# Splitting the 512-token crossbar transposes of a decoder-layer kernel, moving one tile of its last stage, and reordering its opening loads

## The chip, the cores and the metric

The kernel runs on the eight cores of one Trainium2 chip (trn2). Each core takes two of the sixteen sequences, 4096 tokens, and the cores exchange nothing. The metric is the device time in microseconds of the slowest core; lower is better.

## The reference, cut to what matters

One decoder layer on x (16, 2048, 1024), with a half-step feed-forward block on either side of a mixer:

```python
x = x + 0.5 * swiglu(rmsnorm(x, ffn1_norm), ffn1_w_gate, ffn1_w_up, ffn1_w_down)   # hidden width 2816
h = rmsnorm(x, mix_norm)
proj = h @ w_in                      # q_lat 384, kv_lat 256, k_rope 32, xc, gB, gC 1024 each, gates 2048
q = rope(head_norm(rmsnorm(q_lat) @ w_uq)); k, v from rmsnorm(kv_lat) @ w_uk, w_uv   # 8 heads of 96 / 64
y_a = causal_block_attention(q, k, v) @ w_proj_attn
y_b = (gB * conv3(gC * xc)) @ w_proj_conv                    # causal, depthwise, width 3
x = x + (sigmoid(gA) * y_a + sigmoid(gB_) * y_b) @ w_out
x = x + 0.5 * swiglu(rmsnorm(x, ffn2_norm), ffn2_w_gate, ffn2_w_up, ffn2_w_down)
```

swiglu is (silu(h @ w_gate) * (h @ w_up)) @ w_down.

## The kernel before, in words

**Tiling.** A core's 4096 tokens are 32 tiles of 128 (`NTILE`), or 8 groups of 512 (`G`, `NG`). All matmuls are bf16. Three stages follow one another: the first feed-forward block, `ffn(0, 100.0)`; the mixer, a loop over g = 0..7 of `qkv`, `attn`, `conv`, `merge`, `outp`; and the second feed-forward block, `ffn(1, 20000.0)`, called the last stage here. x after the first block (`x1_d`), the normalized input of the mixer (`hm_d`, bf16), x after the mixer (`x2_d`) and the normalized input of the last stage (`h2_d`, bf16) go through HBM.

**A feed-forward block** runs over `NSB` = 4 super blocks s of 1024 tokens, each of two groups j. For s it needs the transposed inputs `hT` of its two groups (three buffers, group g in number g % 3). Then for c = 0..21 it loads one piece `gu` of the gate and up weights (7 buffers; 1 MB of f32 in `ws_d`, cast to bf16 by the load, in the first two super blocks; a bf16 copy in `w1_d` afterwards) and runs 16 matmuls for j = 0 and 16 for j = 1 (L1010), the Silu (L1014) and the product (L1016). The down projection (L1037) is 44 matmuls for each of 8 tiles. The weights `wd` stay in SBUF and come in six pieces in s = 0.

**Where hT comes from.** In the first block, groups 0 and 1 are normalized and transposed on TensorE (function `first`, L959), their eight x tiles loaded by L948; the later groups are transposed by a crossbar DMA of 128 tokens each (L982). In the last stage one crossbar DMA of 512 tokens makes a whole group (L987), and in the mixer one makes `hM` for `qkv`, `conv` and `merge` (L1095).

**The mixer's weights** arrive as pieces of 128 x 1024 bf16 in a ring of eight buffers `rng` (L857, called through `w2load`). `dmm` (L1246) uses one piece for eight matmuls, or a half piece for four; `outp` (L1313) uses four pieces for each half of the output columns. `outp` also loads x1 (L1310), stores x2 (L1319) and h2 (L1336).

**Queues.** Every load and store without a cast, and every crossbar transpose, is issued by SyncE (SP), which takes its instructions in order. Loads with a cast (`wload("pool", ...)`, L847) and the w1 loads (L997) are issued by GpSimd (POOL), again in order with its arithmetic.

**What sets the order.** `Sched` is a planner that runs when the program is built. Each operation has an engine, a modelled cost, a key (lower goes first) and dependences through `Dep` objects: a tile's writer, its readers, and every other tile that overlaps it in SBUF. `order()` plays the program forward; when an engine is free it takes the ready operation of lowest key. The result is a fixed order for each engine. `after=[...]` adds dependences by hand. For a DMA the dependence means its landing. Operations that name the same DMA semaphore also follow one another: the second is issued after the first has landed. `marks2[56 + c]` is the last product of `conv(7)` for channel block c, and holds back the first seven gu pieces of the last stage. `xls[t]` is the load of x tile t in the opening; `xls[4]` and later wait for `xls[t - 2]`.

**SBUF places around the change** (kB above `R0`). In the mixer: hM[0] 22 to 30, qg 30 to 33, SQ 33 to 36, rec 36 to 38, ltT 38 to 40.5, qf 40.5 to 42.5, kf 42.5 to 44.5, QT[0] 44.5 to 52.5 (the queries of even groups), KT[0] 52.5 to 60.5. In the last stage, by `ffn_tiles(2, 0, (28, 36, U + 50), 44, U, 50, U + 58)`: gu 0 to 28, hT[0] 28 to 36, hT[1] 36 to 44, sg 44 to 50, wd 50 to 94, hT[2] at U + 50, which is also the place of hM[1]. rec is written and read by DVE in every head of `attn` (L1228 to L1233), so hT[1] waits for the end of attn(7).

Of the kernel before, what the change touches and what calls it, by code (L numbers as in the profile page):

```python
# [22 lines left out]
G = 512  # L23
TPG = G // 128
# [21 lines left out]
NGU = 7  # L46
# [457 lines left out]
def c_mm(*cols):  # L504
    return sum(max(n, 60) / 2400.0 + 0.0025 for n in cols)
# [18 lines left out]
def build_program():  # L524
# [13 lines left out]
    hm_d = nc.dram_tensor("hm", [TOK, D], BF16, kind="Internal").ap()  # L538
    h2_d = nc.dram_tensor("h2", [TOK, D], BF16, kind="Internal").ap()
# [3 lines left out]
    sc = Sched(nc)  # L543
# [27 lines left out]
    par, mk = sb("par_sb", [128, NPK], F32)  # L571
    d_par = mk()
    sinT, mk = sb("sinT", [128, NTILE, 16], F32)
    d_sin = mk()
    cosT, mk = sb("cosT", [128, NTILE, 16], F32)
    d_cos = mk()
    r16, mk = sb("r16", [128, 16], F32)
    d_r16 = [mk("0"), mk("1")]
    trib, mk = sb("trib", [128, 128], BF16)
    d_tri = mk()  # L580
    gG, mk = sb("gG", [128, 96], F32)
    d_gG = mk()
    gain2, mk = sb("gain2", [128, D], F32)
    d_gain2 = mk()
    negM, mk = sb("negM", [128, 1], F32)
    d_negM = mk()
    mh, mk = sb("mh", [128, 16], F32)
    d_mh = mk()
    hb, mk = sb("hb", [128, 16], F32)
    d_hb = mk()  # L590
    gt4, mk = sb("gt4", [128, 8], F32)
    d_gt4 = mk()
    carry, mk = sb("carry", [128, 8, 2], F32)
    d_carry = [mk(f"{c}", c * 8, c * 8 + 8) for c in range(8)]
    NST = 8
    st_ss, mk = sb("st_ss", [128, NST], F32)
    d_ss = [mk(f"{i}", 4 * i, 4 * i + 4) for i in range(NST)]
    st_rr, mk = sb("st_rr", [128, NST], F32)
# [6 lines left out]
    def ffn_tiles(n, p_gu, p_hT, p_sg, p_act, p_wd, p_xr):  # L605
        F = {}
        F["gu"], F["d_gu"] = [], []
        for i in range(NGU):
            at(p_gu + 4 * i)
            t, mk = sb(f"gu{n}_{i}", [128, 2, 8, 128], BF16)  # L610
            F["gu"].append(t)
            F["d_gu"].append(mk())
        F["hT"], F["d_hT"] = [], []
        for i in range(3):
            at(p_hT[i])
            t, mk = sb(f"hT{n}_{i}", [128, 8, G], BF16)
            F["hT"].append(t)
            F["d_hT"].append([mk(f"_{tt}") for tt in range(TPG)])
        at(p_sg)
        F["sg"], F["d_sg"] = [], []  # L620
        for i in range(3):
            t, mk = sb(f"sg{n}_{i}", [128, G], F32)
            F["sg"].append(t)
            F["d_sg"].append(mk())
        at(p_act)
        F["actT"], mk = sb(f"actT{n}", [128, 2, NFC, G], BF16)
        F["d_act"] = [[mk(f"{c}_{j}", j * NFC * 1024 + c * 1024, j * NFC * 1024 + c * 1024 + 1024) for j in range(2)] for c in range(NFC)]
        at(p_wd)
        F["wd"], mk = sb(f"wd{n}", [128, NFC, 1024], BF16)
        F["d_wd"] = [mk(f"{k}", k * 2048, k * 2048 + 2048) for k in range(NFC)]  # L630
        at(p_xr)
        F["xr"], F["d_xr"] = [], []
        for i in range(3):
            t, mk = sb(f"xr{n}_{i}", [128, D], F32)
            F["xr"].append(t)
            F["d_xr"].append([mk("a", 0, 2048), mk("b", 2048, 4096)])
        return F

    U = 99.75
# [21 lines left out]
    gain1, mk = sb("gain1", [128, D], F32)  # L661
    d_gain1 = mk()

    FF.append(ffn_tiles(2, 0, (28, 36, U + 50), 44, U, 50, U + 58))


    at(0)
# [32 lines left out]
    for i in range(2):  # L700
        at((22, U + 50)[i])
        t, mk = sb(f"hM{i}", [128, 8, G], BF16)
        hM.append(t)
        d_hM.append(mk())
    at(30)
    qg, mk = sb("qg", [128, 768], F32)
    d_qg = mk()
# [132 lines left out]
    def dma(eng, sem, fn, byt, reads=(), writes=(), after=(), key=None, tr=False):  # L840
        cost = 0.6 if eng == "pool" else 1.4 if tr else 0.5
        return op(eng, fn, cost, reads, writes, key=key, sem=sem, byt=byt, after=after, lat=1.0 if tr else 0.0)

    def wload(eng, sem, name, dst, wr, lo=0, hi=None, key=None, after=()):
        o, f = OFF[name]
        hi = f if hi is None else hi
        return dma(eng, sem, lambda e: e.dma_start(out=dst, in_=ws_d[:, o + lo:o + hi]), 128 * (hi - lo) * 4,  # L847
                   writes=wr, key=key, after=after)
# [80 lines left out]
    def ffn(f, base):  # L929
# [10 lines left out]
        def key(v):  # L940
            sc.key = base + v
# [23 lines left out]
        for s in range(NSB):  # L965
            k0 = s * 1000.0
            for j in range(2):
                g = 2 * s + j
                sl = g % 3
                if f == 0:  # L970
                    for tt in range(TPG):
                        t = g * TPG + tt
                        key(k0 - 50 + j * 4 + tt)
                        if g < 2:
                            first(t)
                            continue
                        i = nxt("xin", NXI)
                        dma("sp", f"xin{i}", lambda e, t=t, i=i: e.dma_start(
                            out=xin[i][:], in_=x_d[t * 128:(t + 1) * 128, :]), 524288, writes=[d_xin[i]],
                            after=[marks[16]] if s == 1 else [])  # L980
                        norm(xin[i], d_xin[i], gain0, d_gain0, xn[i], d_xn[i])
                        dma("sp", f"xn{i}", lambda e, sl=sl, tt=tt, i=i: e.dma_start_transpose(  # L982
                            out=hT[sl][:, :, tt * 128:(tt + 1) * 128], in_=xn[i][:]), 400000, tr=True,
                            reads=[d_xn[i]], writes=[d_hT[sl][tt]])
                else:
                    key(k0 - 50 + j * 4)
                    dma("sp", f"h2T{sl}", lambda e, g=g, sl=sl: e.dma_start_transpose(  # L987
                        out=hT[sl][:], in_=h2_d[g * G:(g + 1) * G, :]), 1600000, tr=True,
                        reads=d_h2[g * TPG:(g + 1) * TPG], writes=d_hT[sl])
            for c in range(NFC):  # L990
                key(k0 + c * 10)
                i = nxt("gu", NGU)
                flat = gu[i][:].rearrange("p a k m -> p (a k m)")
                if s < 2:
                    wload("pool", f"gu{f}{i}", f"{f}gu{c}", flat, [d_gu[i]], after=[] if s or c >= NGU else [marks2[56 + c]] if f else [xls[c + 1]] if c else [])
                else:
                    dma("pool", f"gu{f}{i}", lambda e, c=c, flat=flat: e.dma_start(out=flat, in_=w1_d[f, c]), 524288,  # L997
                        reads=[d_w1[f][c]], writes=[d_gu[i]])
# [91 lines left out]
    def qkv(g):  # L1090
# [1 line left out]
        kb = MB + g * 100 - 160 if g else LB + 250  # L1092
        sq, lat_banks = g // GPS, (6, 4) if g == 0 else (6,)
        sc.key = kb - 10
        dma("sp", f"hM{sl}", lambda e: e.dma_start_transpose(out=hM[sl][:], in_=hm_d[g * G:(g + 1) * G, :]), 1600000, tr=True,  # L1095
            reads=d_hm[g * TPG:(g + 1) * TPG], writes=[d_hM[sl]])
        for tt in range(TPG):
            p = tt % 2
            t = g * TPG + tt
# [7 lines left out]
            for b_, d_, n0, n1 in ((A, dA, 0, 384), (B, dB, 384, 672)):  # L1107
                op("pe", [lambda e, k=k, tsl=tsl, b_=b_, n0=n0, n1=n1: e.matmul(b_()[:, 0:n1 - n0], lhsT=hM[sl][:, k, tsl], rhs=wl[:, k, n0:n1],  # L1108
                                                                              start=(k == 0), stop=(k == 7)) for k in range(8)],
                   c_mm(*[n1 - n0] * 8), [d_wl, d_hM[sl]], [d_], after=sc.users(d_ltT[p]))  # L1110

            op("dve", lambda e, A=A: e.tensor_copy(out=latn[:, 0:384], in_=A()[:, 0:384]), c_dve(384), [dA], [d_latn])
            op("dve", lambda e, B=B: e.tensor_copy(out=latn[:, 384:640], in_=B()[:, 0:256]), c_dve(256), [dB, d_latn], [d_latn])
# [259 lines left out]
```

How the kernel before makes its waits and increments, by code:

```python
        def run(e, lst):  # L339
            for it in lst:
                if it[0] == 0:
                    e.wait_ge(it[1], it[2])
                    continue
                o, h = it[1], it[2]
                if o.sem:
                    for f in o.fns:
                        f(e).then_inc(h, 16)
                else:
                    for f in o.fns[:-1]:
                        f(e)
                    o.fns[-1](e).then_inc(h, 1)
```

## Time and profile before

| what | us |
|---|---|
| runs of the kernel, median (lowest to highest of 3) | 3145.55 (3143.01 to 3426.92) |
| the profiled execution's own time | 3150.46 |
| its span on the slowest core, core 5 | 3148.9 |
| spans of the eight cores | 3130.3 to 3148.9 |
| TensorE busy with matmuls in the span | 3044.8 |

The span runs from the first to the last instruction of the core; the execution's own time is 1.6 us longer. Starts in the profile are counted from the span's beginning. An engine name with a q (SPq) is its queue of DMA issues.

### The profile page before, as it was taken

The page shows a single profiled execution, that of the slowest core. Times are in us where ns is not written, and L with a number is a line of the kernel's source. Part 1 is how long each engine was busy: PE and PEld are TensorE (multiplying, and loading weights), DVE is VectorE, ACT ScalarE, POOL GpSimd, SP SyncE. Part 2 cuts the span into 40 slices and gives each one's busy share as a digit, 9 for nine tenths or more (in the row PEclk, how much of TensorE's full clock was granted, in tenths as well). Part 3 has the DMA queues.
Part 4 walks back from the last instruction along what each step waited for, and adds up shares of the span by engine and source line. Part 5 has one row for each costly group of instructions (what it writes and reads, how often), then busy time and mean ns, then how long its engine had stood idle before and what let it go on. Part 6 is the DMA issues. An engine that isn't in the chain of part 4 may idle for free.

```text
span 3148.9 us, 44202 instructions; the slowest of 8 cores (3130.3 to 3148.9 us)
## 1 busy us (share of the span) xinstructions
PE 3044.8 (97%) x14464; PEld 1405.7 (45%) x14464; DVE 1097.7 (35%) x1605; ACT 1006.5 (32%) x1798; POOL 745.2 (24%) x1415
## 2 busy tenths in 40 slices
PE   7999999999999999999999999976999999999999
PEld 3444444444444444444444444432444444444444
DVE  4232132232247473635664736241221121111121
ACT  2112121121124557476436384851210110110110
POOL 2111011111055462625453626210110000000000
PEclk9999999999999999999999999988999999999999
DMA  8986757997454573746584837498686574223212
GB/s 162 170 218 148 185 158 150 170 227 154 97 150 135 141 200 105 193 115 163 151 217 129 218 104 206 101 146 126 149 173 162 121 161 121 73 95 107 74 54 87
DMA packets 345006, 457.51 MB, mean 145 GB/s; under 512 B 198992, under 2 KB 207440, under 8 KB 343376
## 3 DMA queue, kind: packets, MB, share of 16 engines
q1 hardware_dynamic: 306768, 310.69, 37.7%
q0 software_dynamic: 31680, 120.93, 21.2%
q10 hardware_dynamic: 6336, 23.07, 1.9%
q8 instruction: 123, 2.02, 0.3%
q14 instruction: 99, 0.81, 0.1%
HBM read 394.10 MB, written 107.28 MB: 159 GB/s over the span
## 4 chain that ended last, share of the span: by engine, by line
PE 89%; DVE 3%; POOL 2%; issue 2%; SPq 2%; DMA 1%; ACT 1%; DVEq 0%; POOLq 0%; ACTq 0%
PE pb L1010 38%; PE pb L1037 19%; PE pb L1246 18%; PE pb L1213 4%; PE pb L1222 3%; PE pb L1313 3%; PE pb L1108 2%; SPq L987 2%; DMA rng<-w 1%; PE pb L1147 1%; PE pb L1151 1%; DVE zb L1270 1%; POOL rK L1178 1%; DMA xin<-x 0%; ACT pt L1217 0%
## 5 line engine op out<-in xcount | busy, mean ns | idle before, releaser
L1010 PE MATMUL pb<-hT,gu 128*128 128x512 bf16 x5632 | 1222.0, 380 | 2.7 <-DMA hT<-xn 2.4
L1010 PEld LDWEIGHTS pb<-hT,gu 128*128 128x128 bf16 x5632 | 551.5, 98 | 669.1 <-issue 7.5
L1246 PE MATMUL pb<-hM,rng 128*128 128x512 bf16 x2560 | 584.5, 380 | 51.8 <-DMA rng<-w 46.8
L1014 ACT ACTIVATE sg<-pb 128x512 f32<-128x512 f32 x352 | 210.5, 598 | 1278.9 <-PE pb L1010 1251.6
L1037 PE MATMUL pb<-wd,actT 128*128 128x512 bf16 x2816 | 609.7, 379 | 0.0
L1016 DVE TENSOR_TENSOR actT<-sg,pb 128x512 bf16<-128x512 f32 x352 | 242.0, 688 | 936.2 <-PE pb L1010 908.7
L1217 ACT ACTIVATE pt<-pb,negM,rK 128x512 bf16<-128x512 f32 (+3 forms) x640 | 407.0, 719 | 61.8 <-PE pb L1213 53.2
L1037 PEld LDWEIGHTS pb<-wd,actT 128*128 128x128 bf16 x2816 | 275.6, 98 | 331.8
L1246 PEld LDWEIGHTS pb<-hM,rng 128*128 128x128 bf16 x2560 | 249.0, 98 | 348.5 <-issue 58.7
L1041 DVE SCALAR_TENSOR_TENSOR xr<-pb,xr 128x512 f32<-128x512 f32 x128 | 88.2, 691 | 363.5 <-PE pb L1037 348.6
L997 POOL DMA_DIRECT2D gu<-w x88 | 46.7, 531 | 675.4 <-PE pb L1010 669.5
L1290 DVE SCALAR_TENSOR_TENSOR tg<-tg,pb 128x512 f32<-128x512 f32 x128 | 87.9, 687 | 300.2 <-PE pb L1246 264.8
L847 POOL DMA_DIRECT2D gu<-ws x88 | 49.6, 564 | 559.5 <-PE pb L1010 490.5
L1222 PE MATMUL pb<-pt,Vc 128*128 128x512 bf16 (+3 forms) x640 | 174.9, 347 | 3.1 <-POOL pt L1220 2.0
L1213 PE MATMUL pb<-QT,KT 96*128 96x512 bf16 (+3 forms) x640 | 170.3, 347 | 2.0 <-DVE atT L1233 0.8
L1220 POOL TENSOR_TENSOR pt<-pt,trib 128x128 bf16<-128x128 bf16 x256 | 110.1, 443 | 180.1 <-ACT pt L1217 175.9
L1293 POOL TENSOR_TENSOR mg<-tg,tg 128x512 bf16<-128x512 f32 x64 | 81.0, 1265 | 266.0 <-DVE tg L1290 265.3
L1313 PE MATMUL pb<-rng,mg 128*128 128x512 bf16 x512 | 120.7, 385 | 15.5 <-POOL pt L1220 5.7
L1287 ACT ACTIVATE tg<-pb,hb 128x512 f32<-128x512 f32 x128 | 88.5, 691 | 142.6 <-PE pb L1246 138.7
L1246 PE MATMUL pb<-cvT,rng 128*128 128x512 bf16 x512 | 120.8, 379 | 1.1 <-DVE cvT L1273 1.0
L1270 DVE SCALAR_TENSOR_TENSOR zb<-ub,par_sb,zb 128x512 f32<-128x512 f32 x128 | 101.2, 791 | 34.6 <-ACT zb L1268 29.0
L870 ACT ACTIVATE ho<-xr 128x1024 bf16<-128x1024 f32 x32 | 33.8, 1057 | 197.1 <-DVE xr L1041 197.1
(114 smaller groups left out, 1945.1 us busy)
## 6 DMA issues: line engine op xcount, KB each, us to landing
rng<-w SPq DMA_DIRECT2D x448, 256.0 KB, 3.3
gu<-ws POOLq DMA_DIRECT2D x88, 512.0 KB, 8.7
gu<-w POOLq DMA_DIRECT2D x88, 512.0 KB, 4.5
xr<-x SPq DMA_DIRECT2D x67, 512.0 KB, 5.3
w<-gu ACTq DMA_DIRECT2D x44, 512.0 KB, 7.7
w<-ws POOLq DMA_DIRECT2D x32, 522.0 KB, 18.8
x<-xr SPq DMA_DIRECT2D x32, 512.0 KB, 4.9
xm<-x SPq DMA_DIRECT2D x64, 256.0 KB, 4.7
```

The source lines that it names most:

```text
L1010: op("pe", [lambda e, k=k, a=a, b=b, i=i, sl=sl: e.matmul(bank(b), lhsT=gu[i][:, a, k, :], rhs=hT[sl][:, k, :], start=(k == 0), stop=(k == ...
L1014: op("act", lambda e, q=q, bg=bg: e.activation(out=sg[q][:], in_=bank(bg), func=AF.Silu), c_act(512), bg.deps, [d_sg[q]])
L1016: m = op("dve", lambda e, q=q, bu=bu, c=c, j=j: e.tensor_tensor(out=actT[:, j, c, :], in0=sg[q][:], in1=bank(bu), op=ALU.mult), c_dve(512) ...
L1037: op("pe", [lambda e, k=k, b=b, hf=hf, j=j, u=u: e.matmul(bank(b), lhsT=actT[:, j, k, u * 128:(u + 1) * 128], rhs=wd[:, k, hf * 512:(hf + ...
L1213: op("pe", lambda e, h=h, kt=kt, j0=j0, n=n, s_=s_: e.matmul(bank(s_)[:, 0:n].rearrange("p (a b) -> p a b", b=128), lhsT=KT[kt // 4][0:96, ...
L1217: op("act", lambda e, i=i, s_=s_, n=n, kt=kt, h=h: e.activation(out=pt[i][:, 0:n], in_=bank(s_)[:, 0:n], func=AF.Exp, scale=rK[g // GPS][: ...
L1220: op("pool", lambda e, i=i: e.tensor_tensor(out=pt[i][:, 0:128], in0=pt[i][:, 0:128], in1=trib[:], op=ALU.mult), c_pool(128), [d_pt[i][0], ...
L1222: op("pe", lambda e, i=i, h=h, kt=kt, c0=c0, n=n, lo=lo, O=O: e.matmul(O()[:, c0:512], lhsT=Vc[kt // 4][:, kt % 4, h // 2, :, :].rearrange ...
L1246: op("pe", [lambda e, k=k: e.matmul(bank(b), lhsT=wv[:, k, :], rhs=rhs(k), start=(k == 0), stop=(k == K - 1)) for k in range(K)], c_mm(*[5 ...
L1270: op("dve", lambda e, q=q, k_=k_, w0=w0: e.scalar_tensor_tensor(out=zb[q][:], in0=ub[q][:, k_:k_ + 512], scalar=par[:, w0 + k_:w0 + k_ + 1 ...
L1287: op("act", lambda e, ps=ps, q=q, col=col: e.activation(out=tg[q][:], in_=bank(ps), func=AF.Tanh, scale=0.5, bias=hb[:, col:col + 1]), c_a ...
L1313: op("pe", [lambda e, k=k, tt=tt, b=b, W=W: e.matmul(bank(b), lhsT=mg[:, k, tt * 128:(tt + 1) * 128], rhs=W[k // 2][0][:, (k % 2) * 512:(k ...
```

## The change

Four edits.

1. The 512-token crossbar transposes are split into four of 128 tokens: for `hT` in the last stage (key one higher for each, all four on the semaphore `h2T{sl}`, each waiting only for its own tile of h2) and for `hM` in the mixer (four semaphores, four dependences; the matmuls of L1108 for one tile now need that tile's part alone, `conv` and `merge` still need all four).
2. In the last stage hT[1] moves from 36 to 44.5, the place of QT[0]; sg moves to 36 and wd from 50 to 52.5.
3. sg has two buffers in place of three (only two were used).
4. In the opening, piece c of gu waits for x tile min(7, 2c + 1). Before, piece 0 waited for none and piece c for x tile c + 1.

```diff
@@ ffn_tiles
-        for i in range(3):
+        for i in range(2):
             t, mk = sb(f"sg{n}_{i}", [128, G], F32)
@@ build_program
-    FF.append(ffn_tiles(2, 0, (28, 36, U + 50), 44, U, 50, U + 58))
+    FF.append(ffn_tiles(2, 0, (28, 44.5, U + 50), 36, U, 52.5, U + 58))
...
-        d_hM.append(mk())
+        d_hM.append([mk(f"_{tt}") for tt in range(TPG)])
@@ ffn, f == 1
-                    key(k0 - 50 + j * 4)
-                    dma("sp", f"h2T{sl}", lambda e, g=g, sl=sl: e.dma_start_transpose(
-                        out=hT[sl][:], in_=h2_d[g * G:(g + 1) * G, :]), 1600000, tr=True,
-                        reads=d_h2[g * TPG:(g + 1) * TPG], writes=d_hT[sl])
+                    for tt in range(TPG):
+                        t = g * TPG + tt
+                        key(k0 - 50 + j * 4 + tt)
+                        dma("sp", f"h2T{sl}", lambda e, t=t, tt=tt, sl=sl: e.dma_start_transpose(
+                            out=hT[sl][:, :, tt * 128:(tt + 1) * 128], in_=h2_d[t * 128:(t + 1) * 128, :]), 400000, tr=True,
+                            reads=[d_h2[t]], writes=[d_hT[sl][tt]])
@@ the gu load
-                    wload("pool", f"gu{f}{i}", f"{f}gu{c}", flat, [d_gu[i]], after=[] if s or c >= NGU else [marks2[56 + c]] if f else [xls[c + 1]] if c else [])
+                    wload("pool", f"gu{f}{i}", f"{f}gu{c}", flat, [d_gu[i]], after=[] if s or c >= NGU else [marks2[56 + c]] if f else [xls[min(7, 2 * c + 1)]])
@@ qkv
-        dma("sp", f"hM{sl}", lambda e: e.dma_start_transpose(out=hM[sl][:], in_=hm_d[g * G:(g + 1) * G, :]), 1600000, tr=True,
-            reads=d_hm[g * TPG:(g + 1) * TPG], writes=[d_hM[sl]])
+        for tt in range(TPG):
+            t = g * TPG + tt
+            dma("sp", f"hM{sl}{tt}", lambda e, t=t, tt=tt: e.dma_start_transpose(
+                out=hM[sl][:, :, tt * 128:(tt + 1) * 128], in_=hm_d[t * 128:(t + 1) * 128, :]), 400000, tr=True,
+                reads=[d_hm[t]], writes=[d_hM[sl][tt]])
...
-                   c_mm(*[n1 - n0] * 8), [d_wl, d_hM[sl]], [d_], after=sc.users(d_ltT[p]))
+                   c_mm(*[n1 - n0] * 8), [d_wl, d_hM[sl][tt]], [d_], after=sc.users(d_ltT[p]))
```

## Rows read from the trace of the kernel before

**Rows 1.** The page: its head, and busy time by engine

```profile
span 3148.9 us, 44202 instructions; the slowest of 8 cores (3130.3 to 3148.9 us)
...
PE 3044.8 (97%) x14464; PEld 1405.7 (45%) x14464; DVE 1097.7 (35%) x1605; ACT 1006.5 (32%) x1798; POOL 745.2 (24%) x1415
```

**Rows 2.** What TensorE waited for after 2030 us: total, times, longest

```profile
PE pb L1246 <- DMA rng<-w: 46.8, 1, 46.8
PE pb L1313 <- DMA rng<-w: 5.7, 1, 5.7
```

**Rows 3.** The chain that ended last, 2060 to 2290 us: start, length, what

```profile
2066.50 1.73 PE pb L1246 x8
...
2090.14 43.47 SPq L987
...
2153.58 3.35 PE pb L1246 x8
...
2244.58 6.09 SPq L987
...
2250.76 11.49 DMA rng<-w
...
2262.74 8.56 PE pb L1313 x32
```

**Rows 4.** DMA issues, 2087.5 to 2100 us: the last figure is issue to landing

```profile
rng<-w SPq DMA_DIRECT2D x2, 256.0 KB, 9.4
gu<-ws POOLq DMA_DIRECT2D x1, 512.0 KB, 10.2
...
gu<-ws POOLq DMA_DIRECT2D x1, 512.0 KB, 50.8
hT<-h SPq DMA_TRANSPOSE x1, 60.0
```

**Rows 5.** Stretches of core 5: busy time by engine, PEclk, DMA share, GB/s

```profile
2080.00:2090.00 10.00, 10.00 (x50) 4.59 (x49) 7.74 (x12) 5.29 (x10) 4.96 (x10) 1.00 0.93 232
...
2115.00:2120.00 5.00, 0.00 (x0) 0.00 (x0) 0.00 (x0) 0.00 (x0) 0.00 (x0) 0.50 1.46 73
```

**Rows 6.** Crossbar transposes by line: ns min/median/max of an issue, time to landing

```profile
L982 SPq DMA_TRANSPOSE hT<-xn x24: 1222/1224/2484, 195.6 to 722.0; - x24
...
DMA to landing us min/median/max: 3.1/3.4/6.9
...
L1095 SPq DMA_TRANSPOSE hM<-hm x8: 4066/4356/20680, 639.0 to 1869.2; - x8
```

**Rows 7.** Timeline: last uses of QT[0] and rec, two transposes of the last stage

```profile
1894.45 0.22 PE L1213 MATMUL pb<-QT,KT 96*128 96x128 bf16 x1 [0.18 <-ACT pt L1217]
...
2089.38 0.69 DVE L1233 TENSOR_TENSOR atT<-pb,rec 64x512 bf16<-64x512 f32 x1
...
2381.89 19.71 SPq L987 DMA_TRANSPOSE hT<-h  x2
```

**Rows 8.** The chain over the whole span: the last stage's second super block begins

```profile
2461.24 151.95 PE pb L1010 x704
```

**Rows 9.** DMA queues from 1.8 to 17 us: packets, MB, share of 16 engines

```profile
q1 hardware_dynamic: 756, 2.38, 50.5%
q0 software_dynamic: 144, 0.52, 29.4%
```

**Rows 10.** Timeline of the opening: x tiles 1 and 3 start, first L1010

```profile
13.89 1.06 ACT L952 ACTIVATE xn<-xin 128x1024 bf16<-128x1024 f32 x1 [6.37 <-DMA xin<-x]
...
16.43 1.06 ACT L952 ACTIVATE xn<-xr 128x1024 bf16<-128x1024 f32 x1
...
24.22 6.53 PE L1010 MATMUL pb<-hT,gu 128*128 128x512 bf16 x24 [0.26 <-DVE hT L961]
```

**Rows 11.** What TensorE waited for, on core 6, the core of the shortest span

```profile
PE pb L1246 <- DMA rng<-w: 33.9, 1, 33.9
PE pb L1313 <- DMA rng<-w: 5.3, 1, 5.3
```

## The prediction

> **What bounds the kernel now.** I read the page first: TensorE is busy 3044.8 of 3148.9 us [rows 1], so no other engine bounds the kernel, and a change that adds or removes no matmul can win only from the 104 us in which TensorE is idle and from matmuls at the lower clock. The list of TensorE's waits names the largest holes: 46.8 us and 5.7 us, both at matmuls whose weights come through the ring [rows 2]. The chain shows what made the ring late [rows 3]. At 2090.14 SP issues one 512-token transpose of h2, and the issue takes 43.47 us. The ring load behind it can go out only then, near 2133.7, and the matmul that needs it starts at 2153.58. A second, smaller copy of the same follows at 2244.58: 6.09 us for a transpose, then the ring load, which lands after 11.49 us.
>
> Why this transpose is slow can be read from its neighbours. A transpose of the same size in the mixer typically holds SP for 4.36 us [rows 6]; this one held it for ten times that and landed after 60.0 us [rows 4]. The casting gu loads are in flight with it: the one issued at 2088, ahead of it, landed in 10.2 us, and one issued beside it took 50.8 us [rows 4]. At 2115 to 2120 the DMA engines are full (share 1.46) but move 73 GB/s, against 232 GB/s at 2080 to 2090 [rows 5]. So transposes and casting loads slow each other, and SP's ring loads stand behind. The granted clock was meanwhile 0.50, the 1.2 GHz level [rows 5]. The first eight matmuls afterwards took 3.35 us where eight take 1.73 [rows 3].
>
> The transpose goes out at this bad moment because of its place: hT[1] overlaps rec, whose last use is the end of attn(7), at 2089.38 [rows 7]. By then `marks2` has let gu loads go.
>
> **The change part by part.** *hT[1] into QT[0]'s place.* QT[0] is last read by attn(6), at 1894.45 [rows 7], almost 200 us before it is needed. Its h2 rows are long in HBM. The keys of its four pieces are the highest waiting, so the planner fills free time of SP with them, just after 1895. By the code no casting load is in flight then: those of the mixer's weights end with the first block, and the gu pieces wait for `marks2`. Each piece should cost what L982 shows, 1.22 us to issue and 3.4 us to land [rows 6]: 4 x 1.22 = 4.9 us of SP against 43.47. They go past SP's queue of qkv(7): its small transposes, ring loads and x stores, which each may be held by a piece, or by its wait for the piece before, for a few us. The ring's cover of 8 x 1.73 = 13.8 us hides that; without it up to 4 x 3.4 = 13.6 us would show. At 2090 SP now goes on with ring loads. What goes is the wait of 46.8 us [rows 2] and 3.35 - 1.73 = 1.6 us at the low clock [rows 3]. Together 48.4 us.
>
> *What is late next there.* The gu loads and the ring share the engines, now without a transpose. Ring loads issued just before 2090 landed in 9.4 us beside gu loads [rows 4], under the 13.8 us of cover. I take 1.5 us of new waiting, bounds 0 and 11 (the first rival).
>
> *The third group, hT[2], at 2244.* Its place is free only when merge(7) has read hM[1], as before. But a piece holds SP for 1.2 us in place of 6.09, and the last ring load has the lower key, so it can go between pieces. The hole of 5.7 us and the 8.56 - 4 x 1.73 = 1.6 us of slow matmuls [rows 2, 3] sum to 7.3. The gu and wd loads remain, and the ring load's landing was 11.49 us. I take 5.5 us gained, bounds -10 and 7.3: the low end because the four pieces share a semaphore, so three of them wait on SP for a landing each, with stores and x1 loads behind.
>
> *Groups 0 and 3 to 7.* Group 0 stays where it is, before any gu load. The later ones had 79 us from 2382 until the next super block's first matmul at 2461 [rows 7, 8]; two of them held SP for 19.71 us [rows 7] and no wait of TensorE followed [rows 2]. Split, I cost them at nothing. The cover is the down projection; the price without it is in the last rival.
>
> *hM in four pieces.* The same rows through the same queue: 4 x 1.22 = 4.9 us in place of 4.36 [rows 6], eight times, with other work between. L1108 may start after one piece, but I saw no wait of TensorE for hM that this would end. Nothing, plus or minus 6 us because the planner's whole order shifts.
>
> *sg, and wd 2.5 kB up.* No instruction changes. sg now overlaps rec and ltT, wd's first piece KT[0] alone; all are free by 2090, before the Silu needs them. Nothing.
>
> *The opening.* From 1.8 to 17 us (15.2 us) the cast queue moved one gu piece (0.52 MB written) in 29.4% of the engines' time, 4.5 us; the other queue 2.38 MB in 50.5%, 7.7 us, so 1.7 us for an x tile of 0.52 MB [rows 9]. Before, gu 0 starts first and x tile 1 is there only at 13.89, tile 3 at 16.43; the first L1010 starts 7.8 us after tile 3, at 24.22, a part of it because DVE is still at tiles 1 and 2 [rows 10]. After: x tiles 0 to 3 take 4 x 1.7, par 0.4, and shares of gu 0, so tile 3 is there at 11 to 12 us and hT[0] whole by about 18; gu 0 goes out at about 7.5, when x tile 1 is there, and shares with x 2 to 5. The engines start at 2.5; x 0 to 4 are 8.5, par 0.4, gu 0 4.5, x 5 1.7, landing 1: 18.6. TensorE starts at about 18.5, 5.7 us earlier. Then gu 1 and 2 come later than before, and I charge 1.7 us of gaps. Gain 4 us, bounds -5 (x tile 7 comes late and group 1's products stall the fixed order) and 6.
>
> A rule speaks against the splits: the Trainium skill, DMA: Bandwidth & Descriptors, section Rules for kernel authors, asks for many small transfers to be coalesced into a large one. By it, four landings of 3.4 us one behind another (13.6 us) would stand for every whole transpose, 16 times, and if all of it were on the path the change would lose far more than it wins; the rows show TensorE waiting for the ring and not for a transpose [rows 2], so the rule would change the sum only where the landings hold up SP, which is the last rival's case.
>
> **The sum.** 48.4 - 1.5 + 5.5 + 0 + 4 = 56.4 us. From the profiled execution's 3150.5 that leaves 3094.1. The median of the runs is 4.9 us lower; a part of this is probably the hole's own size, which differs (33.9 + 5.3 us on core 6 [rows 11]) and now goes, so I keep half: **3092 us**. A cross-check: without the two holes core 5 would span 3148.9 - 52.5 = 3096.4 us and core 6, the shortest, 3130.3 - 39.2 = 3091.1 [rows 1, 2, 11]. What sets the two apart now is mostly the holes.
>
> **The rivals.** *The ring becomes short of bandwidth.* From 2090 to 2120 six gu pieces at 4.5 us, 17 ring pieces at 0.85 (half an x tile) and some five tiles of outp(6) at 0.85 need 46 us of the engines in 30. For it: the share is already 0.93 at 2080 to 2090 [rows 5]. Against it: ring loads landed in 9.4 us there and the gu pieces can be late without harm. If 15 us of backlog falls on the ring, less the spare 13.8 - 9.4 = 4.4 us, 11 us remain: 3092 + 10 = 3102, and 3110 if the opening gives nothing too.
>
> *More than 2% is gained.* The new order also closes 10 us of the small holes in the mixer, which together with the opening make up the rest of the 104 us idle, and the opening gives its whole 6 us, 2 more than in the sum: 3092 - 12 = 3080 (2% below the median is 3082.6; 2% either way is about what a measurement of this kernel can tell from no change). For it: the first tile of hM is there sooner, and group 1 of the last stage is ready as filler. Against it: no single one of those holes comes near the two of rows 2, and nothing here speeds the engines that make them.
>
> *The second group still goes late.* The planner might leave the pieces of hT[1] behind other work of SP until the gu loads run. Then the stall stays in part: about 3140. SP's free time after 1895 speaks against it.
>
> *Slower than before: the shared semaphore.* Beside casting loads a 512-token transpose took 60 us [rows 4], 15 us per 128 tokens, and each of three pieces makes SP wait for the landing of the one before. At 2244.6 the last ring load would go out up to 45 us late, near 2291, and land at 2302 in place of 2262 [rows 3]: 40 us. At 2382 two groups together take 8 x 15 = 120 us where 79 are free: 41 us. That is 81 us lost against the 48.4 + 4 won, with the 7.3 us hole still there, so 28.6 lost in all: 3150.5 + 28.6 - 2.4 is about 3177. It decides from about 12 us a piece. Against it: the pair at 2382 took 19.71 us for eight such parts with casting loads in flight [rows 7], 2.5 us each.
>
> **How the numbers follow.** The forecast has 0.60, the short ring 0.14, more than 2% 0.17, the late group 0.05, slower 0.04. I leave out the late group, slower, and the far part of the two others: 3076 to 3112. The forecast's own range is 3084 to 3101. Faster by over 2%: 0.17 and the forecast's lower edge, 0.20. The last rival's 3177 is 1% above the median; slower by over 2% would need twice its loss, 0.02. The rest, 0.78, is within 2%.
>
> **What would show it.** Right: L987 x32 with issues near 1.2 us, four of them between 1895 and 1930; no DMA wait over 5 us on L1246 after 2030; gu loads near 2100 landing in about 10 us; PEclk 1.00 through 2105 to 2155; the first L1010 at 18 to 19 us. Wrong: a wait for rng at 2100 to 2130 (short ring); transposes of L987 after 2080 with hT[1] as output; waits of L1313 for rng or xm of tens of us; TensorE idle between 25 and 40 us by more than 5 us, which would take the opening's gain away.

## The result and the profile after

| | before | changed kernel |
|---|---|---|
| median of the runs, us | 3145.55 | 3122.89 |
| the profiled execution's own time | 3150.46 | 3120.22 |
| span of the slowest core (its number) | 3148.9 (5) | 3118.6 (4) |
| spans of the eight cores | 3130.3 to 3148.9 | 3104.9 to 3118.6 |

The ratio is 0.9927 (95% interval 0.9904 to 0.995): 0.7% faster, where 1.7% was forecast. The measured 3122.89 us lies 31 us above the forecast of 3092 and 11 us above the upper end of the range, 3112. The kernel did get faster, and by less than 2%, as said; the size came out wrong. Some executions of every kernel are some per cent longer, with the cores of one half of the chip or of both at a lower granted clock, and all ratios here leave them out.

The head of the page and the busy times, against [rows 1]:

```profile
span 3118.6 us, 44257 instructions; the slowest of 8 cores (3104.9 to 3118.6 us)
...
PE 3050.8 (98%) x14464; PEld 1406.6 (45%) x14464; DVE 1095.6 (35%) x1605; ACT 1004.9 (32%) x1798; POOL 742.7 (24%) x1415
```

TensorE's span fell by 30.3 us, but its busy time rose by 6.0 us with the same 14464 matmuls: taken together they ran a little slower than before. Its idle time fell only from 104.1 to 67.8 us.

SP's timeline of the changed kernel shows the four pieces of hT[1] where the forecast put them, between 1906 and 1935 us:

```profile
1906.42 1.29 SPq L989 DMA_TRANSPOSE hT<-h  x1
...
1914.51 2.68 SPq L989 DMA_TRANSPOSE hT<-h  x1
...
1922.60 1.30 SPq L989 DMA_TRANSPOSE hT<-h  x1
...
1934.66 1.24 SPq L989 DMA_TRANSPOSE hT<-h  x1
```

All 32 of them in the last stage, by line (ns min/median/max of an issue, then us to landing):

```profile
L989 SPq DMA_TRANSPOSE hT<-h x32: 1231/1279/4199, 1906.4 to 2821.7; - x32
...
DMA to landing us min/median/max: 3.3/4.8/19.0
```

What TensorE waited for, total, times, longest, over the whole span of the changed kernel; the second row answers to the 46.8 us of [rows 2], and the 5.7 us there has no successor:

```profile
PE pb L1251 <- DVE cvT L1278: 12.3, 9, 2.9
...
PE pb L1251 <- DMA rng<-w: 5.0, 1, 5.0
```

So the two large holes went, as forecast. What is left of the first, in the chain of waits after 2090 us, is no longer a transpose holding SP but a ring load that lands late (start, length, what):

```profile
2107.41 16.01 DMA rng<-w
2123.42 0.24 issue
2123.66 3.43 PE pb L1251 x8
```

The load goes out at 2107.41 and lands after 16.01 us, more than the cover of 13.8 us. The eight matmuls behind it take 3.43 us, the pace of 1.2 GHz, as the 3.35 us in [rows 3]. That hole is 5 us; four of the eight cores have one, of 4.8 to 5.7 us, the others none. Behind the opening, most of the other waits in the list lie in the mixer, where the forecast had booked nothing. Compare the mixer, 960 to 2030 us, before:

```profile
PE pb L1246 <- DVE cvT L1273: 4.7, 6, 1.5
...
PE pb L1313 <- POOL mg L1293: 2.8, 1, 2.8
...
PE pb L1246 <- POOL mg L1293: 0.7, 1, 0.7
```

and in the changed kernel:

```profile
PE pb L1251 <- DVE cvT L1278: 11.6, 8, 2.9
PE pb L1318 <- POOL mg L1298: 5.6, 2, 2.8
PE pb L1251 <- POOL mg L1298: 3.5, 1, 3.5
```

These three kinds of wait were 8.2 us together and are 20.7 now; all of TensorE's waits in that stretch together went from 25.0 to 37.1. The new ones are single holes of up to 3.5 us, at 1041, 1515, 1735 and 1962 us, behind engines (DVE, GpSimd) whose instructions the change does not touch; a hole of 2.8 us near 1585 stood there before as well. TensorE's timeline of the changed kernel (start, busy time, operation; in brackets the idle time ahead of it and what ended it) shows what each costs besides:

```profile
1044.75 3.56 PE L1251 MATMUL pb<-hM,rng 128*128 128x512 bf16 x8 [3.52 <-POOL mg L1298]
...
1737.68 1.87 PE L1318 MATMUL pb<-rng,mg 128*128 128x512 bf16 x4 [2.83 <-POOL mg L1298]
```

Eight matmuls of 128x512 after the hole take 3.56 us, twice the 1.73 us of [rows 3], four take 1.87: the granted clock fell to its lower level, and stayed there from 1044.8 to 1048.2, 1737.7 to 1741.1 and 1966.4 to 1969.8 us. The first of these stretches (length, busy PE, PEld, DVE, ACT, POOL with counts, then granted clock, DMA share, GB/s):

```profile
1044.80:1048.20 3.40, 3.40 (x9) 1.21 (x10) 0.96 (x1) 0.00 (x0) 0.11 (x1) 0.50 0.28 54
```

Three of the four new holes thus cost themselves and about 1.7 us more. After the fourth, 2.60 us near 1515, the clock of this core stayed at 1.00. The waits added 12.1 us and the slow stretches three times 1.7, together 17 us.

### The profile page after: what moved, and what is told of

It reads as the page before. It is cut to its first block, busy times and chain, and to the rows that moved or that the text cites. A ratio compares the mean times of both kernels' runs of the same rounds, so it can differ in the third digit from the quotient of the medians.

```text
span 3118.6 us, 44257 instructions; the slowest of 8 cores (3104.9 to 3118.6 us)
## 1 busy us (share of the span) xinstructions
PE 3050.8 (98%) x14464; PEld 1406.6 (45%) x14464; DVE 1095.6 (35%) x1605; ACT 1004.9 (32%) x1798; POOL 742.7 (24%) x1415
## 4 chain that ended last, share of the span: by engine, by line
PE 88%; POOL 4%; issue 3%; DVE 3%; DMA 1%; ACT 1%; POOLq 0%; SPq 0%; DVEq 0%; ACTq 0%
PE pb L1012 39%; PE pb L1039 19%; PE pb L1251 17%; PE pb L1218 4%; PE pb L1227 4%; PE pb L1318 3%; PE pb L1113 2%; POOL rK L1183 1%; DMA xr<-x 1%; PE pb L1152 1%; DMA rng<-w 1%; PE pb L1156 0%; DVE qg L1162 0%; DVE ssh L1165 0%; DVE zb L1275 0%
## 5 line engine op out<-in xcount | busy, mean ns | idle before, releaser
L1012 PE MATMUL pb<-hT,gu 128*128 128x512 bf16 x5632 | 1223.6, 380 | 3.6 <-DMA hT<-xn 2.0
L1012 PEld LDWEIGHTS pb<-hT,gu 128*128 128x128 bf16 x5632 | 551.9, 98 | 671.4 <-issue 10.8
L1222 ACT ACTIVATE pt<-pb,negM,rK 128x512 bf16<-128x512 f32 (+3 forms) x640 | 405.0, 715 | 65.9 <-PE pb L1218 56.4
L999 POOL DMA_DIRECT2D gu<-w x88 | 46.8, 531 | 672.0 <-PE pb L1012 666.2
```

The source lines that it names most:

```text
L1012: op("pe", [lambda e, k=k, a=a, b=b, i=i, sl=sl: e.matmul(bank(b), lhsT=gu[i][:, a, k, :], rhs=hT[sl][:, k, :], start=(k == 0), stop=(k == ...
L1222: op("act", lambda e, i=i, s_=s_, n=n, kt=kt, h=h: e.activation(out=pt[i][:, 0:n], in_=bank(s_)[:, 0:n], func=AF.Exp, scale=rK[g // GPS][: ...
```

## The experiments

Two theories stood after the result. By the first the loss sits in the mixer: L1108's wait for its own quarter of hM lets the planner write another order for TensorE. By the second it sits in the transposes themselves, four in place of one. The ring at 2100 us and the opening were separate questions. "Us" in the table is the ratio times 3145.55; each ratio is to executions of the kernel before taken beside it.

| run | what it is | ratio, 95% interval | us |
|---|---|---|---|
| e1 | new places alone | 0.9873, 0.985 to 0.9895 | 3105.6 |
| e2 | hM in four with the finer wait, alone | 1.0082, 1.005 to 1.0113 | 3171 |
| e3 | hM in four, L1108 waits for all | 0.9997, 0.9983 to 1.0011 | 3144.6 |
| e5 | changed kernel, L1108 waits for all | 0.9872, 0.9855 to 0.9888 | 3105.3 |
| e6 | e1 and the new opening | 0.9863, 0.9844 to 0.9883 | 3102.5 |
| e7 | e1 and the last stage's splits | 0.9869, 0.9849 to 0.9889 | 3104.3 |
| e8 | e1 with gu loads held back further | 0.9841, 0.9826 to 0.9856 | 3095.5 |
| e14 | before, with plain copies | 0.9931, 0.9896 to 0.9966 | 3123.8 |
| e16 | e14, gu loads held back | 0.9838, 0.982 to 0.9856 | 3094.6 |
| e17 | e16 with the new opening | 0.9838, 0.9823 to 0.9853 | 3094.6 |

**e1: the new places alone.**

```diff
-        for i in range(3):
+        for i in range(2):
...
-    FF.append(ffn_tiles(2, 0, (28, 36, U + 50), 44, U, 50, U + 58))
+    FF.append(ffn_tiles(2, 0, (28, 44.5, U + 50), 36, U, 52.5, U + 58))
```

> The kernel before with the new places in the last stage alone (hT[1] at 44.5, sg at 36 with two buffers, wd at 52.5); every 512-token transpose stays whole and the opening is the old one. The theory that the move is what wins: the 46.8 us wait for the ring goes and 1.6 us at the low clock with it, 3145.5 - 48 = 3097 us, the 5.7 us wait before L1313 stays. The theory that the early transpose or the new places are what costs in the mixer: the small holes of the changed kernel (3.5 us near 1041, 2.6 near 1514, 2.8 near 1735, 2.9 near 1962) appear here too and the time is 3112 to 3117 us.

Measured: 1.3% faster, 40 us. The new places alone win more than the whole change. TensorE's order through the mixer is that of before. Two ring waits are left on the slowest core (on the others 2.2 to 8.4 us at L1246, nothing to 2.6 at L1313):

```profile
PE pb L1246 <- DMA rng<-w: 4.2, 1, 4.2
...
PE pb L1313 <- DMA rng<-w: 2.4, 1, 2.4
```

A 512-token transpose of hT[1], issued at 1891.67 us with no casting load in flight, held SP for 5.43 us. So the place wins, not the split. And the third group's hole shrank from 5.7 to 2.4 us although its transpose is still whole and held SP for 7.39 us (6.09 before). What got shorter is the landing of the ring load behind it, 6.95 us in place of 11.49.

**e2: hM in four pieces with the finer wait, on the kernel before.**

```diff
-        dma("sp", f"hM{sl}", lambda e: e.dma_start_transpose(out=hM[sl][:], in_=hm_d[g * G:(g + 1) * G, :]), 1600000, tr=True,
-            reads=d_hm[g * TPG:(g + 1) * TPG], writes=[d_hM[sl]])
+        for tt in range(TPG):
+            t = g * TPG + tt
+            dma("sp", f"hM{sl}{tt}", lambda e, t=t, tt=tt: e.dma_start_transpose(
+                out=hM[sl][:, :, tt * 128:(tt + 1) * 128], in_=hm_d[t * 128:(t + 1) * 128, :]), 400000, tr=True,
+                reads=[d_hm[t]], writes=[d_hM[sl][tt]])
...
-                   c_mm(*[n1 - n0] * 8), [d_wl, d_hM[sl]], [d_], after=sc.users(d_ltT[p]))
+                   c_mm(*[n1 - n0] * 8), [d_wl, d_hM[sl][tt]], [d_], after=sc.users(d_ltT[p]))
```

> The kernel before with the hM edit alone: four transposes and L1108 waiting for its own tile's part. The order theory and the hardware theory both expect the mixer's new holes: 3145.5 + 15 to 18 = 3161 to 3163 us, with the 46.8 us wait still there. The theory that the early hT[1] pieces are to blame expects no change, 3145 us.

Measured: 0.8% slower than before, 26 us by the ratio. Of its six executions in the ratio five took 3164 to 3170.5 us and one 3194.9; without that one the loss is 21 us. TensorE's waits from 960 to 2030 us are those of the changed kernel, two of the three rows to the digit:

```profile
PE pb L1249 <- DVE cvT L1276: 9.8, 8, 2.8
PE pb L1316 <- POOL mg L1296: 5.6, 2, 2.8
PE pb L1249 <- POOL mg L1296: 3.5, 1, 3.5
```

**e3: the same four transposes, but L1108 waits for all four**, as it waited for the whole before.

```diff
-                   c_mm(*[n1 - n0] * 8), [d_wl, d_hM[sl][tt]], [d_], after=sc.users(d_ltT[p]))
+                   c_mm(*[n1 - n0] * 8), [d_wl, d_hM[sl]], [d_], after=sc.users(d_ltT[p]))
```

> The kernel before with hM made by four transposes, but L1108 still waiting for all four, which gives TensorE the same order of matmuls as before. The order theory (the finer wait lets the planner begin the latent projections of qkv earlier, and the order that follows has holes): 3145 to 3147 us and the mixer's small holes of before. The hardware theory (four transposes take more of SP's queue and land one behind another): the same 15 to 18 us as with the finer wait, 3161 to 3163 us.

Measured: no difference, 0.9997. TensorE's instructions stand in the order of before one for one, and the holes are those of before:

```profile
PE pb L1249 <- DVE cvT L1276: 4.1, 5, 1.5
...
PE pb L1316 <- POOL mg L1296: 2.8, 1, 2.8
```

The 32 issues are there and cheap (ns min/median/max):

```profile
L1097 SPq DMA_TRANSPOSE hM<-hm x32: 1232/1302/13807, 635.6 to 1869.8; - x32
```

e2 and e3 differ in one list of dependences and in no DMA. The second theory is out: for hM, four transposes in place of one cost nothing that these runs can tell, and what costs is the wait.

**e4 and e5: the changed kernel with that one wait whole.** The edit is e3's, on the changed kernel. e4 gave no ratio, and e5 is the same kernel again.

> The changed kernel with one edit taken back: L1108 waits for all four pieces of hM, which are still made by four transposes. The order theory: the mixer's new holes go, and with them 15 to 18 us: 3122.9 - 16 = 3107 us, 1.2% below before. The hardware theory and the theory of the early pieces: 3123 us, no difference from the changed kernel.

> The changed kernel with L1108 waiting for all four pieces of hM, once more, since the run before was disturbed. The four undisturbed cores of that run spanned 3098 to 3102 us, against 3105 to 3119 in the changed kernel. The order theory: 3104 to 3107 us, ratio to before 0.987 to 0.988. If the finer wait were not the cause: 3123 us, 0.993.

Measured: in the profiled execution of e4 cores 0 to 3 spanned 3098.1 to 3102.0 us, and one other execution took 3105.6; e5 took 3104.3 to 3106.6 us, ratio 0.9872. Against the changed kernel's 0.9927 the one dependence is worth 0.0055, 17 us. The intervals of the two do not overlap. The mixer's waits are back to 6.7 and 3.2 us:

```profile
PE pb L1251 <- DVE cvT L1278: 6.7, 6, 1.8
PE pb L1318 <- POOL mg L1298: 3.2, 1, 3.2
```

From 2030 us on, a ring wait remains, larger than in the changed kernel (2.4 to 8.2 us on the eight cores); why it is larger was not tried:

```profile
PE pb L1251 <- DMA rng<-w: 8.2, 1, 8.2
```

**e6 and e7: the two other parts, each on top of e1.** e6 adds the new waits of the opening's gu loads, e7 the four transposes of a group in the last stage, both as in the change's diff.

> The kernel before with the new places and the new opening, all transposes whole. Against the new places alone (3103 to 3106 us) this gives the opening's worth. My prediction's value for it was 4 us won: 3100. The trace of the changed kernel shows the first L1010 about 6 us earlier, but 3 to 7 us more from there to the first down projection, partly at the low clock; by that it is worth nothing: 3103 to 3106 us.

> The kernel before with the new places and the last stage's transposes in four pieces on the shared semaphore; hM whole, old opening. Against the new places alone: my prediction expected the wait before L1313 near 2200 (2.4 us there, 5.7 before) to go, 1 to 3 us won, 3101 to 3104. The rival of the shared semaphore, which also takes part in TensorE's order, expects a new hole of 2 us and a slow stretch near 1950: 3105 to 3108 us.

Measured: 0.9863 and 0.9869 beside e1's 0.9873, all three within each other's intervals. Neither part is worth anything that these runs can tell. In e7 the wait for the ring at L1315 (L1313 of before) is gone. But from about 1925 us on the planner's order is another one, with a hole of 2.2 us at cvT near 1956 where e1 has 0.6, and the ring wait is 6.5 us in place of 4.2. The longest hole in the first row, 2.3 us, lies at 1159, where the order is still e1's:

```profile
PE pb L1248 <- DVE cvT L1275: 7.8, 5, 2.3
PE pb L1248 <- DMA rng<-w: 6.5, 1, 6.5
```

**e8: on e1, the first seven gu loads let go at twice the distance.**

```diff
-after=[] if s or c >= NGU else [marks2[56 + c]] if f else ...
+after=[] if s or c >= NGU else [marks2[min(63, 56 + 2 * c)]] if f else ...
```

> The kernel with the new places alone, and the first seven gu loads of the last stage held back further: piece c waits for the product of channel block min(7, 2c) of conv(7) in place of block c. If the wait for the ring that is left near 2107 (0 to 4.2 us, and up to 7 us at the low clock) comes from the casting loads that share the DMA engines with the ring (the short-ring rival), it goes: PEclk 1.00 there on all cores, 3098 to 3101 us. If it has another cause, 3103 to 3106 us as before, or more if the pieces now come too late.

Measured: 3094.6 to 3098.2 us, ratio 0.9841, the best of the kernels that compute the whole layer, ahead of both the kernel before and the changed one. The L1246 ring wait is gone and 3.2 us at L1313 are left. The stretches 2100 to 2110 and 2110 to 2120 us (length, busy PE, PEld, DVE, ACT, POOL, then granted clock, DMA share, GB/s), first e1:

```profile
2100.00:2110.00 10.00, 6.98 (x33) 2.95 (x31) 3.57 (x5) 3.09 (x4) 1.38 (x4) 1.00 1.03 195
2110.00:2120.00 10.00, 8.80 (x28) 3.42 (x29) 2.88 (x4) 1.31 (x2) 0.49 (x2) 0.66 0.92 253
```

and e8:

```profile
2100.00:2110.00 10.00, 10.00 (x49) 4.51 (x47) 5.55 (x8) 2.64 (x4) 1.09 (x4) 1.00 0.99 234
2110.00:2120.00 10.00, 10.00 (x48) 4.55 (x47) 4.48 (x7) 2.10 (x3) 2.50 (x6) 1.00 0.93 244
```

In both the engines are full or nearly so. With fewer gu loads among them (3 issued from 2080 to 2115 us, 5 in e1) the ring's loads there land in time (7.2 us at the median, 15.3 in e1), TensorE is never idle, and the clock stays at 1.00 in place of 0.66. From e1 to e8 the ratio falls by 0.0032, 10 us; the middle times, 3102.8 and 3095.3 us, are 7.5 us apart. e1's two ring waits are 6.6 us together, and the matmuls at the low clock behind them come on top. The intervals just touch, so the size is less certain than the wait that went.

**e14 to e17: plain copies in the transposes' place.** To separate the transposing from the traffic, every crossbar transpose is replaced by a plain copy that moves the same 256-byte runs to the same tile, a 512-token one by four copies. These four kernels leave the transposition out, so that the products work on untransposed tiles; all other operations stay.

```diff
-                    dma("sp", f"h2T{sl}", lambda e, g=g, sl=sl: e.dma_start_transpose(
-                        out=hT[sl][:], in_=h2_d[g * G:(g + 1) * G, :]), 1600000, tr=True,
+                    dma("sp", f"h2T{sl}", [lambda e, t=g * TPG + tt, tt=tt, sl=sl: e.dma_start(
+                        out=hT[sl][:, :, tt * 128:(tt + 1) * 128], in_=h2_d[t * 128:(t + 1) * 128, :].rearrange("p (k m) -> p k m", k=8)) for tt in range(TPG)], 1600000, tr=True,
```

e14 is the kernel before so changed, e15 the changed kernel. e16 is e14 with all seven gu loads waiting for `marks2[63]`, e17 adds the new opening to it.

> The kernel before, its planned order kept, with every crossbar transpose replaced by plain copies of the same bytes in the same runs of 256 bytes (128 tokens each; a 512-token transpose becomes four copies issued one after another). The transposition is left out, so the time is that of other data in the same places. Does the 43 us issue near 2090 come from the crossbar, or from many short runs beside casting loads? Short-run theory (each short packet takes turns with a 4 KB packet of a casting load): the four copies near 2090 together hold SP for 30 us or more, the wait for the ring stays above 30 us, 3135 to 3150 us. Crossbar theory: they hold it for under 10 us and the wait goes, 3095 to 3103 us.

> The changed kernel with the same replacement, its planned order kept; the transposition is left out. The order theory says that the mixer's new holes (near 1041, 1514, 1735, 1962) come from the planned order alone, so they are here as well with plain copies: 3115 to 3123 us, 15 to 20 us slower than the plain version of before if the stall near 2090 goes there. If they come from how the transposes run, they go: 3098 to 3105 us.

> The plain version of before with one edit more: the first seven gu loads of the last stage all wait for the last product of conv(7), so no casting load runs beside the copies at 2090; the transposition is left out. Against the plain version of before: by the short-run theory 40 us or so are won (3095 to 3103 us), by the crossbar theory nothing but what is left of the short ring, 0 to 8 us.

> The plain version of before with the gu loads held back, which runs at 3092.5 to 3094.3 us with all eight cores within 4 us of each other, and the new opening as the one edit more; the transposition is left out. With nothing else unsteady the opening's worth can be read. My predicted 4 us: 3089 to 3090 us. Worth nothing (6 us earlier, the same given back at the low clock and in a hole near 25 us): 3092 to 3095 us.

Measured: e14 is 0.7% faster than before, by two executions only, 3111.4 and 3134.2 us. In the second, the profiled one, cores 2 and 3 spanned 3132.7 and 3131.4 us and the other six 3103.6 to 3109.6, so its true gain is probably nearer to 1%. SP's timeline at the place of [rows 3]'s 43.47 us, first e14, with the gu loads in flight:

```profile
2087.50 13.35 SPq L987 DMA_DIRECT2D hT<-h  x4
```

and e16, without them:

```profile
2087.95 5.66 SPq L987 DMA_DIRECT2D hT<-h  x4
```

Same place in the order, same bytes: the transpose beside casting loads held SP for 43.47 us, plain copies beside the same loads 13.35, plain copies without them 5.66. The 13.35 is neither the 30 us or more that the one theory expected nor the under 10 of the other. The ring wait went from 46.8 to 6.2 us in e14 and to 0.3 in e16. So the transposing was needed for the large stall, and casting loads slow even plain copies. That a real transpose at this place would be quick without casting loads is argued, from e1's 5.43 us elsewhere: the fourth corner, the real transposes with the gu loads held back in the kernel before, has no result (e9, e12), and neither have e10 and e13 (e1 with all seven gu loads held back) and e11 (e8 with the new opening).

The third group's hole is another matter. e14 has it at 5.4 us, beside 5.7 before, though its copies there held SP for only 3.78 us; e16, without the casting loads, does not have it:

```profile
PE pb L1314 <- DMA rng<-w: 5.4, 1, 5.4
```

e15 took 3120.9 and 3145.7 us, and has no ratio. Its mixer shows the changed kernel's holes although there is no crossbar transpose left in it:

```profile
PE pb L1251 <- DVE cvT L1278: 12.6, 8, 2.9
PE pb L1318 <- POOL mg L1298: 5.6, 2, 2.8
PE pb L1251 <- POOL mg L1298: 3.5, 1, 3.5
```

Its TensorE order is the changed kernel's. That is a second sign that the order makes the holes, and not how the transposes run. e17 equals e16, 0.9838, with executions of 3092.6 to 3096.3 us against 3092.5 to 3094.3: the opening is worth nothing there, where little else disturbs the comparison.

## Why the prediction was wrong

**Right: the large hole and its cause.** "4 x 1.22 = 4.9 us of SP against 43.47" measured 1.29 + 2.68 + 1.30 + 1.24 = 6.5 us, at 1906 to 1935, just after the last use of QT[0]. The move was priced at 48.4 us less what the ring keeps; e1 gained 40 and e8, with the ring covered, 50. e1's 5.43 us and e14's 13.35 fit the reading that casting loads and a crossbar transpose slow each other, with the fourth corner open.

**Right: groups 0 and 3 to 7, sg, wd.** No wait of TensorE in the changed kernel after 2030 us is put down to an hT transpose. The slower rival by the shared semaphore did not occur: pieces landed in 4.8 us at the median and 19.0 at most, under the 12 us a piece from which it would have decided, but for single ones.

**The step that failed most: "hM in four pieces. Nothing, plus or minus 6 us because the planner's whole order shifts."** The forecast named the mechanism and bounded it at a third of its size. It measured 17 us (e5 against the changed kernel); on the kernel before it measured 21 to 26 (e2). The argument given, that no wait of TensorE would end, was right and answered only half of the question: a looser dependence can also start waits. The trace shows how. In e2's order of TensorE the first difference is that L1108's product for a tile of the next group stands ahead of conv and merge products of this one. The orders of GpSimd and DVE change with it, while those of e3 are before's. GpSimd in the changed kernel, just before the hole that ends at 1044.75:

```profile
1040.08 1.64 POOL L1183 TENSOR_TENSOR rK<-ssh,mh 128x8 f32<-128x8 f32 x1
1041.68 0.73 POOL L1194 TENSOR_TENSOR rpb<-qg,sinT 128x256 f32<-128x256 f32 x1
...
1042.82 0.46 POOL L1196 TENSOR_TENSOR qg<-rpa,rpb 128x128 f32<-128x128 f32 x1
1043.23 1.26 POOL L1298 TENSOR_TENSOR mg<-tg,tg 128x512 bf16<-128x512 f32 x1
```

TensorE is idle from 1041.23 (1044.75 - 3.52) and waits for mg, while GpSimd works on qkv's rK, rpb and qg, for which no matmul waits at that moment (DVE's qf does). In the kernel before mg near there also stands behind rK, rpb and qg, but it starts at 1038.45 and no hole follows. In the mixer's first 140 us the changed kernel loses 3.4 us of matmul time that way, 131.72 us busy against 135.09. Changed kernel:

```profile
960.00:1100.00 140.00, 131.72 (x660) 63.17 (x659) 85.91 (x134) 82.08 (x152) 76.27 (x151) 0.99 0.54 131
```

before:

```profile
960.00:1100.00 140.00, 135.09 (x680) 64.55 (x679) 85.62 (x134) 79.77 (x146) 78.10 (x149) 1.00 0.56 146
```

That e2's order costs and e3's does not is shown; that it costs by way of GpSimd is read from this one hole and, at the others, from what ended them (mg, cvT), and was not tried separately. By what comparison of modelled times the planner chose L1108 is not settled.

**Mis-sized: the ring's new waiting, 1.5 us, bounds 0 and 11.** The rival "the ring becomes short of bandwidth" came true in part: its row is the load of 2107.41 with 16.01 us to land, against 9.4 of [rows 4]. e1 to e8 puts it at 7.5 to 10 us where 1.5 were charged, inside the bound. The argument against it was that loads had landed in 9.4 us there, but that was measured just ahead of the stall. From 2090 to 2133.7 no ring load went out, since SP was stuck, and the two that followed were slow, in a row of the kernel before that the forecast did not use (the last figure is issue to landing):

```profile
rng<-w SPq DMA_DIRECT2D x2, 256.0 KB, 19.1
```

The sum of that rival is also off by 4 us: 3102 with nothing from the opening is 3106, not 3110.

**Mis-sized: the third group, 5.5 us.** The hole did go, as said, but its cause was misread: in e14 it stands with SP held for 3.78 us and the ring load landing after 16.4, in e1 it is less than half with SP held for 7.39 and the load landing after 6.95. So it follows the ring load's landing more than SP's hold. And e7 against e1 shows no gain (0.9869, 0.9873): the whole transpose leaves only 2.4 us, and the pieces came with another order near 1950 us, which may have given that back.

**Wrong: the opening, 4 us.** The first L1012 starts about 6 us earlier, near 18.2 against 24.22 in [rows 10], as worked out. e17 shows that none of it reaches the end; e6, 3 us below e1 with intervals of 6 us either way, agrees but could not tell 4 us from nothing. The granted clock and the gaps say where it goes (columns as above). Changed kernel:

```profile
18.00:24.00 6.00, 5.76 (x14) 2.11 (x15) 0.75 (x1) 1.15 (x2) 0.74 (x2) 1.00 0.96 209
24.00:31.00 7.00, 5.01 (x27) 2.37 (x26) 4.27 (x5) 2.68 (x5) 4.23 (x8) 0.76 0.78 178
```

before:

```profile
24.00:30.00 6.00, 5.78 (x22) 2.40 (x23) 2.66 (x3) 1.75 (x3) 1.34 (x3) 1.00 1.00 201
```

From 18 to 24 us TensorE is busy and finishes 14 matmuls, where the kernel before finishes 22 in its first 6 us. Its timeline has the same, and again a wait for a normalized tile:

```profile
18.24 6.55 PE L1012 MATMUL pb<-hT,gu 128*128 128x512 bf16 x16 [1.58 <-DVE hT L961]
...
27.22 0.68 PE L959 MATMUL pb<-idb,xn 128*128 128x128 bf16 x8 [1.99 <-DVE xn L955]
```

Sixteen matmuls take 6.55 us where 24 took 6.53 in [rows 10]. 0.41 us each is the pace of the lower level. The row's 1.00 is no reading there, for the trace's first record of the clock is at 24.2 us (at 26.7 in the kernel before), and from 24 to 31 us the clock is 0.76. TensorE starts earlier and runs slower. An estimate from these rows: about 6.0 us at the lower level in place of 2.4 cost 1.8 us, the stretch near 27.6 to 31.0 costs 1.7 and the gap 2.0, together 5.5 of the 6 us.

The forecast charged 1.7 us of gaps and no slow matmuls.

**The choice on the profile's 4.9 us.** The forecast took 56.4 us from the profiled execution and landed 53.5 below the median, 2.9 less. The profiled execution of the changed kernel is 2.7 us below its median, so no such difference is left to test the choice by.

The runs close the account. For the new places the forecast had 48.4 - 1.5 - 2.9 = 44 us and e1 measured 40. For all the rest but the wait it had 5.5 + 4 = 9.5 us, and e5 gained 0.3 more than e1. The wait took 17. So 4, 9 and 17 us are missing, 30 of the 31. The 6 to 8.5 us by which the ring was sized too small belong to the first of these; it is smaller because the stall's removal gave more than its term (e8, with the ring covered, gained 50). Each comparison has an interval of 5 us or more either way, so the sizes fit but do not prove each other.

## What to carry to other kernels

Where a planner writes the order, an edit of one dependence is an edit of the whole order: keep the old dependence while you change the data movement, time the two apart (e2 and e3), and cost a looser wait at more than nothing even if it frees only one operation. When a stall goes, size what follows it by the traffic that the stall had kept away, not by rows from just before it, and let a prefetch that has slack wait longer before it competes with a ring that has none. Before splitting a slow transfer, ask what runs beside it: here moving it away from the casting loads gave all of the gain, and splitting it as well gave none. The split alone, at the old place, was not run.

## What the hardware showed unexpectedly

At one place a crossbar transpose beside casting loads took far longer than its bytes: 43.47 us of issue against 5.43 for the same transpose with no casting load in flight (e1), and against 13.35 for plain copies beside the same loads (e14). How much it is varies: beside casting loads too, the pair at 2381.89 in the kernel before held SP for 19.71 us together [rows 7], and a pair in e1 for 27.43. What makes the difference was not tried. And a short hole can cost more than itself: after the changed kernel's holes of 2.8 to 3.5 us in the mixer the granted clock of the slowest core stood at its lower level, 1.2 GHz, for about 3.4 us, so that eight matmuls took 3.56 us in place of 1.73. It need not: in e5 the clock stayed at 1.00 after a hole of 3.2 us, and 32 matmuls took 7.07 us, full pace:

```profile
1575.78 7.07 PE L1318 MATMUL pb<-rng,mg 128*128 128x512 bf16 x32 [3.22 <-POOL mg L1298]
```
